# Token-tile lists of the first stage shifted by one tile, first products taken in halves

**Profile.** One profiled execution on the slowest core, in us unless ns is written; L12 is line 12 of the kernel. 1 busy time (PEld: TensorE's weight loads), 2 busy tenths in 40 slices (PEclk: granted clock), 3 DMA queues, 4 the chain that ended last, 5 costly groups with the idle time before them and its releaser, 6 DMA issues.

```text
span 3158.3 us, 51208 instructions
## 1 busy us (share of the span) xinstructions
PE 3060.8 (97%) x18240; PEld 2923.7 (93%) x18240; DVE 1698.0 (54%) x2926; ACT 1111.3 (35%) x2275; POOL 1504.0 (48%) x1377
## 2 busy tenths in 40 slices
PE   7999999999999999999999999999988999999998
PEld 6995899999999998899999999999978999999998
DVE  3006456444444447675665857567586444444444
ACT  4225333222222224354443444444353222222223
POOL 6113354656666652345242442524324556566662
PEclk9999999999999999999999999999999999999999
DMA  4110011111111111212122122221210111111111
GB/s 128 40 40 19 26 42 34 40 53 40 40 53 53 40 40 41 67 55 73 57 67 75 54 70 59 67 60 56 79 36 29 52 40 40 53 40 40 53 52 72
DMA packets 235710, 163.85 MB, mean 52 GB/s; under 512 B 7386, under 2 KB 217362, under 8 KB 235536
## 3 DMA queue, kind: packets, MB, share of 16 engines
q1 hardware_dynamic: 224536, 146.42, 15.9%
q10 hardware_dynamic: 11040, 15.66, 1.4%
HBM read 147.20 MB, written 15.58 MB: 52 GB/s over the span
## 4 chain that ended last, share of the span: by engine, by line
PE 67%; POOL 11%; issue 10%; DVE 6%; ACT 3%; DMA 2%; POOLq 0%; SPq 0%; DVEq 0%; ACTq 0%
PE bank L665 31%; PE bank L987 16%; PE bank L906 7%; POOL wlo L2638 5%; PE bank L656 3%; DMA stage<-in_ffn_w_gate 2%; POOL w_fifth L2638 2%; PE bank L1185 2%; PE bank L1190 1%; PE bank L1222 1%; PE bank L1191 1%; PE bank L1228 1%; POOL arena L2655 1%; POOL arena L2652 1%; PE bank L1047 1%
## 5 line engine op out<-in xcount | busy, mean ns | idle before, releaser
L665 PE MATMUL bank<-xhi,whi 128*128 128x368 f32 x1920 | 650.6, 339 | 17.9 <-POOL xlo L2571 4.4
L665 PE MATMUL bank<-xlo,whi 128*128 128x368 f32 x1920 | 637.0, 332 | 0.0
L665 PE MATMUL bank<-xhi,wlo 128*128 128x368 f32 x1920 | 635.3, 331 | 0.0
L2638 POOL TENSOR_TENSOR wlo<-stage,whi 128x512 fp32r<-128x512 f32 x260 | 345.2, 1339 | 215.0 <-ACT whi L1555 215.0
L906 PE MATMUL bank<-xlo,whi 128*128 128x368 f32 x1200 | 396.2, 330 | 0.0
L906 PE MATMUL bank<-xhi,whi 128*128 128x368 f32 x1200 | 395.3, 329 | 0.0
L906 PE MATMUL bank<-xhi,wlo 128*128 128x368 f32 x1200 | 394.6, 329 | 0.0
L665 PEld LDWEIGHTS bank<-xhi,whi 128*128 128x128 f32 x1920 | 363.3, 189 | 31.2 <-issue 17.1
L2161 DVE TENSOR_TENSOR h<-h,bank 128x368 f32<-128x368 f32 x480 | 257.9, 537 | 232.8 <-PE bank L987 232.5
L2546 POOL TENSOR_TENSOR wlo<-stage,whi 128x1024 fp32r<-128x1024 f32 x72 | 179.7, 2496 | 421.1 <-ACT whi L1367 421.0
L2098 DVE TENSOR_TENSOR arena<-arena,bank 128x368 f32<-128x368 f32 x280 | 150.3, 537 | 409.7 <-PE bank L906 406.8
(11 more groups left out here) (291 smaller groups left out, 6252.7 us busy)
## 6 DMA issues: line engine op xcount, KB each, us to landing
stage<-in_ssd_w_in SPq DMA_DIRECT2D x48, 512.0 KB, 4.1
stage<-in_ffn_w_gate SPq DMA_DIRECT2D x44, 512.0 KB, 4.1
stage<-in_ffn_w_up SPq DMA_DIRECT2D x44, 512.0 KB, 4.2
stage<-in_ffn_w_down SPq DMA_DIRECT2D x44, 512.0 KB, 4.2
stage<-in_cf_w_pw SPq DMA_DIRECT2D x24, 512.0 KB, 4.1
arena<-in_state_ssm SPq DMA_DIRECT2D x16, 512.0 KB, 5.0
out_ss_s<-arena SPq DMA_DIRECT2D x16, 512.0 KB, 3.6
stage<-in_ssd_w_out SPq DMA_DIRECT2D x16, 512.0 KB, 5.2
```

The costliest lines, as they stand in the source:

```text
L665: mm = pe.matmul(bank[b][:, 0:TC], w[:, slot, w0:w0 + P], x[:, k, cs], start=n == 0, stop=n == 3 * len(offs) - 1)
L2638: pool.tensor_tensor(w_l, ring_source(i), w_h.bitcast(F32), ALU.subtract).then_inc(k_lo, 1)
```

**Starting point.**

| | before |
|---|---|
| median of 3 runs | 3162.22 us (3161.18 to 3162.3) |
| time of the profiled execution | 3160.04 us |
| its span | 3158.3 us |
| PE busy | 3060.8 us (97%) |
| DVE, ACT, POOL busy | 1698.0, 1111.3, 1504.0 us |
| PE busy from 0 to 70 us of the span | 49.9 us of 70 |
| granted PE clock, 50 to 60 and 70 to 80 us | 0.83 and 0.66 of full speed |
| chain of waits from 0 to 140 us | PE product L665 58.1%, POOL L2585 8.6%, PE turns L656 7.5% |

**Task.**

```python
def rmsnorm(x, g):
    xf = x.astype(jnp.float32)
    y = xf * lax.rsqrt(jnp.mean(xf * xf, axis=-1, keepdims=True) + EPS)
    return (y * g.astype(jnp.float32)).astype(x.dtype)

def conformer_conv(h, hist, w_pw1, b_pw1, w_dw, b_dw, ln_g, ln_b, w_pw2, b_pw2):
    u = h @ w_pw1 + b_pw1                                # 1104 x 1024 by 1024 x 2048
    g = u[..., :D_CONV] * jax.nn.sigmoid(u[..., D_CONV:])
    ...

# trunk, layer 0: hn = rmsnorm(h, norm_mix[0]); mix, cc = conformer_conv(hn, ...); h = h + mix
```

**Modification.** PE turns the raw rows of tile t+1 ahead of the scaled rows of tile t. DVE scales tile t ahead of the gains of tile t-1. ACT copies a raw half tile ahead of the high part of the tile before it. ACT makes one small Sqrt ahead of its first tile. The products of chunk 0 are cut in halves of four row blocks and put between the turns of the tiles 4 to 8; the products of chunk 1 stand behind all turns, ahead of those of chunk 2.

```diff
-            def pw1_first(c, v):
-                pe.wait_ge(x_lo, 3 * c + 3)
-                if c == 0:
-                    unit_ready(U_PW1 + v)
-                dense(3 * v + c, v, FULL, xhi, xlo, c)
+            def pw1_half(c, v, half):
+                if not half:
+                    pe.wait_ge(x_lo, 3 * c + 3)
+                    if c == 0:
+                        unit_ready(U_PW1 + v)
+                dense(3 * v + c, v, FULL, xhi, xlo, c, range(4 * half, 4 * half + 4))
 ...
             turn(bank[3][:, 0:2 * KT], prow[0:2 * KT, 0, :], 2 * KT).then_inc(cstep, 1)
+            turn_tokens(1)
             turn_scaled(0)
-            for t in range(1, 4):
+            for t in range(2, 5):
                 turn_tokens(t)
-                turn_scaled(t)
+                turn_scaled(t - 1)
 ...
-            turn_tokens(4)
-            pw1_first(0, 0)
+            turn_tokens(5)
             turn_scaled(4)
-            turn_tokens(5)
+            pw1_half(0, 0, 0)
+            turn_tokens(6)
+            turn_scaled(5)
+            pw1_half(0, 0, 1)
+            turn_tokens(7)
+            turn_scaled(6)
             pe.wait_ge(cstep, 4)
-            pw1_first(0, 1)
-            turn_scaled(5)
-            turn_tokens(6)
-            turn_scaled(6)
-            turn_tokens(7)
-            pw1_first(1, 0)
+            pw1_half(0, 1, 0)
+            turn_tokens(8)
             turn_scaled(7)
-            turn_tokens(8)
-            pw1_first(1, 1)
+            pw1_half(0, 1, 1)
             turn_scaled(8)
-            pe.wait_ge(x_kept[0], XT)
-            pe.wait_ge(x_kept[1], XT)
-            pw1_first(2, 0)
-            pw1_first(2, 1)
+            for c in (1, 2):
+                for v in range(2):
+                    if c == 2 and v == 0:
+                        pe.wait_ge(x_kept[0], XT)
+                        pe.wait_ge(x_kept[1], XT)
+                    pw1_half(c, v, 0)
+                    pw1_half(c, v, 1)
 ...
-                if t == 0:
-                    act.wait_ge(consts, 2)
 ...
+            act.wait_ge(consts, 2)
+            act.activation(wspec[:, 0, 0:1], eps[:], ACT.Sqrt)
             for t in range(XT):
                 squares(t)
-                if t == 1:
+                keep_tokens(act, t, 0)
+                if t == 0:
 ...
                 if t:
                     high_part(t - 1)
-                keep_tokens(act, t, 0)
 ...
-                if t == 4:
+                if t == 5:
 ...
-            for t in range(XT):
+            scale_rows(0)
+            keep_tokens(dve, 0, 1)
+            for t in range(1, XT):
                 scale_rows(t)
+                gains(t - 1)
                 keep_tokens(dve, t, 1)
-                gains(t)
+            gains(XT - 1)
```

**After the run.** Change in run time: +0.21%.

The changed kernel takes 3167.28 us (median of 20 runs, 3162.87 to 3169.91); the kernel before, run beside it, takes 3160.79 us (20 runs). The ratio is 1.0021 with a 95% interval of 1.0014 to 1.0027: slower by 0.2%. The profiled execution took 3164.68 us, with a span of 3162.9 us against 3158.3.

What follows compares the result with a forecast made beforehand. The next products' start (71.36 us) was taken as the bound; POOL's chain and PE's list both gave 62.5, a gain of 8.9 us. With scaling hold-ups against it and clock gains for it: 3153.3 us, 3148.5 to 3158.3 (8 in 10).

Steps and rivals of the forecast that it cites:

- Where the time is set: Behind the first stage: the start of the next run of products, 71.36 us before, shifts everything behind it equally.
- The two paths: To the next products: POOL's low parts and weight block, and PE's own list; both were to give a start near 62.5.
- 8.1 us off this chain: POOL's chain to the next products: both chunk 1 products, 4.07 us each, go behind tile 8's turn, so low parts end earlier.
- The table load of 1.28 us: At 8.31 us: the early Sqrt takes this load off the start, making 9.4 us at most with the 8.1.
- PE's list done near 62.5 us: PE ahead of the next products: six products end near 57.5, small ones near 62.5, by less idle time and waiting.
- POOL's hold-up of the scalings: DVE's scaling beside POOL: 2.84 us instead of 0.75; two extra slow ones cost 4 us, of which half may show.
- The strongest way to slower: Scaling behind POOL: seven tiles pay 2.1 us more each, 14.6 against 9.4 won: 3167 us; slower by over 0.2%: chance 0.03.

**Why the prediction was wrong.**

Forecast were 3153.3 us, 0.28% faster than before; measured were 3167.28 us, 0.21% slower (0.14% to 0.27%).

**The main cause** is the new order on DVE: it scales tile t+1 ahead of the gains of tile t. (The scaling and the gains are DVE's two multiplications of a tile, ahead of PE's turn of it and behind; then ACT rounds it to its high part and POOL writes its low part; ACT's squares and root come ahead of the scaling.) That closes two rings, closed paths through the engines' lists. One goes through ACT: gains of t, high part of t, squares of t+2, root, reciprocal, scaling of t+2, gains of t+1. The other goes through POOL: its low part of t-1 holds up the scaling of t+1 that runs beside it, and behind that scaling wait the gains of t, the high part of t and the low part of t. In the changed kernel the two share the scaling and run together, at 5.33 us for each of the last tiles; the ring through POOL sets this, as the one through ACT took 4.64 us with the hold-up taken away. With DVE's order alone put back the kernel took 3158.82 us; with that order alone put into the old kernel it took 3168.99 us, 0.32% slower than before. With either ring opened while the other stayed, it took 3158.70 us (ACT's squares one tile ahead) and 3160.11 us (POOL's low parts held until two scalings on); with both opened, 3152.05 us, 0.21% faster than before.

**Where the time is set: right.** The prediction said that everything hangs on when the next run of products can start, 71.36 us before. It started at 77.27 us, 5.9 us later; less 0.9 us by a better clock in its first 72 matmuls (13.82 us instead of 14.75, at a granted clock of 0.88 instead of 0.82) that is 5.0 us; the spans of the two profiled executions differ by 4.6 us and the medians by 6.5 us. The two paths that it named, POOL's and PE's own list, were close in the changed kernel too: PE's, which the chain of waits shows, was through at 77.27 us, and POOL's low part of the next weight block near 76.9 us (an estimate: its pair of blocks started at 74.52 us, and one took 2.35 us before).

**"8.1 us off this chain", the step that failed.** The prediction took the two products of 4.07 us that stood ahead of the turn of tile 8 in PE's list, moved them behind it, and subtracted them from the end of the last low part: 46 us instead of 55.19. It ended at 60.72 us. The subtraction holds only if the turn is ready as soon as PE is. PE was indeed freed: with its old list put back into the changed kernel, the next products started at 87.74 instead of 77.27 us and the kernel took 3176.18 us. Not all of these 10.5 us are PE's: 4.79 us of waiting there come from a parameter copy that ACT's new list has one tile later. With the lists of both PE and ACT old, and only DVE's new, the start was 83.20 us. But the turn of tile 8 then waited for the ring, and was done at 56.16 us, where in the old kernel it was done at 51.8. The orders of DVE and ACT were named in the change, and no term of the sum was made of them: the prediction did not follow one tile round the four new lists.

**The table load of 1.28 us: off ACT, not off the path.** The prediction took it off the start as well. The first root is there 1.7 us earlier (1.3 by the table load, 0.4 by rows that landed earlier in this execution), but PE now turns the raw rows of tile 1 ahead of the scaled rows of tile 0, and those wait for DVE to copy tile 0 away, a copy that stands behind a scaling. The first low part started at 15.06 us, against 14.81 before.

**PE's list done near 62.5 us: too early even without the rings.** The prediction let PE's first six products end at 57.5 us and the small ones behind them at 62.5. In the kernel with both rings open the six products ended at 60.11 us and the next ones started at 65.79 us. All of chunks 1 and 2, 16.15 us, stand behind the last turn, and the turns themselves end at 43.96 us. So with the rings out of its way the change moved that start by 5.6 us instead of 8.9.

**POOL's hold-up of the scalings: named, but put in as a cost to be added.** The prediction named the scaling's 2.84 us instead of 0.75 while POOL works, and gave it 2 to 4 us. The nine scalings took 13.8 us instead of 10.6, so by itself that is near. What was missed is where it stands: ahead of the gains it is part of a ring. When only the squares were moved, so that no scaling waited for its root, the scalings ran into POOL's low parts, took 19.7 us in all, and the tiles still came every 5.3 us. The strongest way to slower that the prediction named ended at 3167 us, near the result, by luck: its premise, seven scalings with 2.1 us more each, was not what happened: none of the nine grew by more than 0.7 us.

**What to carry to other kernels.**

Where several engines pass tiles to each other and each works through a list, a shift of one engine's list by a tile has to be walked round all of them: write down which item of each list stands behind which, and add up the time of every closed path, divided by the number of tiles that one turn takes it on; the longest one is the time for each tile, and moving work off an engine outside it does not change it. Here two small edits beside the change, one on ACT and one on POOL, turned a loss of 0.21% into a gain of 0.21%. An operation that is held up by another engine without a semaphore can show in the chain of waits as "issue" behind its first hundredths, and the other engine's timeline tells whose end it follows.

**What the runs showed of the hardware.**

- A scaling of 128x1024 elements in f32 on DVE takes 0.75 us alone. Started during one of POOL's subtractions (low parts, 128x1024, SBUF to SBUF) it ended 0.5 to 0.6 us behind POOL's end, whatever it had waited: 1.44, 2.72 and 2.84 us were seen. The other way round, a low part on POOL that started 0.08 us behind a scaling took 2.92 us instead of 2.4. The gains and the copies, which read PSUM, kept their 0.6 to 0.7 us beside POOL.
- Held back until DVE was through, POOL lost nothing: the last low part ended at 47.83 us with the extra wait and at 56.00 us without it, squares ahead in both.
- The granted PE clock was 0.50 from 20 to 30 us and 0.67 from 30 to 40 us in the changed kernel, where PE was busy for 6.3 of each 10 us and not in the chain of waits; from 10 to 20 us it had been busy for 5.6 of 10 us, at 1.00. With the old list of PE, whose whole products were in the chain, two runs of 24 matmuls took 6.67 and 5.85 us at a granted clock of 0.61 and 0.71, behind waits of 4.79 and 2.26 us, instead of 4.07.
